# SBUF arenas placed at the weights' remainder by 256, and GpSimd making some low parts in the modulated layers

## The chip, the cores and the metric

The kernel runs on one core of one Trainium2 chip. The metric is the device time of one execution in microseconds, the median of several. The core has TensorE (PE, with its weight loads shown as PEld), VectorE (DVE), ScalarE (ACT), GpSimd (POOL) and SyncE (SP). PE, DVE, ACT and POOL read and write SBUF, PE writes to PSUM alone, and POOL reaches no PSUM. Each engine works through its own queue in order; they meet by semaphores.

## What is computed

Two transformer blocks stand one behind the other, 256 tokens of width 1024, all in float32. The first has a feed-forward layer, a mixer (windowed attention beside a causal convolution), a second feed-forward layer and a gated embedding. The second has three layers whose normalised input is scaled and shifted by vectors made from a condition `c`, and these three are the ones that the second part of the change touches:

```python
def second_block(x, c, w_ada, b_ada, g_pre, g_post, ...):
    mods = (silu(c) @ w_ada + b_ada)           # sh1, sc1, gt1, sh2, sc2, gt2, sh3, sc3, gt3
    h = rmsnorm_2(x, g_pre[0]) * (1 + sc1) + sh1
    x = x + 0.5 * gt1 * rmsnorm_2(swiglu_2(h, w_gu1, w_dn1), g_post[0])
    h = rmsnorm_2(x, g_pre[1]) * (1 + sc2) + sh2
    y = token_mixer(h, w_in, ...)
    x = x + gt2 * rmsnorm_2(y, g_post[1])
    h = rmsnorm_2(x, g_pre[2]) * (1 + sc3) + sh3
    x = x + 0.5 * gt3 * rmsnorm_2(swiglu_2(h, w_gu2, w_dn2), g_post[2])
```

`swiglu` is `(silu(h @ Wg) * (h @ Wu)) @ Wdown` with 2816 hidden columns. There are four such layers in the program: f0 and f1 in the first block, f2 and f3 in the second. The three modulated layers are called f2, mix2 (the token mixer) and f3.

## The kernel before

**Products.** A float32 product is made of three fast ones: each operand is split into a high part (rounded to `float32r`) and a low part (the rest), and `hi*hi + hi*lo + lo*hi` is accumulated in PSUM. Of the weights ACT makes the high part `w_hi` (L634) and DVE the low part `w_lo` (L1150). Of the activations the stationary tiles are `a_hi`/`a_lo` (also `b_hi`/`b_lo`) of shape 128 x 8 chunks x 256 tokens, and in the down projections `hid_hi`/`hid_lo`, 128 x 22 chunks x 256.

**Weights.** SP loads them in units of 512 KB into a ring of eight (`raw`); a slot is loaded again when PE's semaphore `used` says that the unit was used. ACT and DVE split the units two ahead of what PE needs.

**Places in SBUF.** `place` gives a tile its address, either the next free one or a given base, so that tiles of different stages share an arena. ARENA2 (from 148896) holds the tables of the modulation, the convolution's spectrum and the mixer's operands; ARENA (from 173568) holds `hid_hi`, `hid_lo`, `h`, `sg`, `hid`, and in other stages the convolution's `u_hi`, `u_lo`, `ys_hi` and more. In bytes within a partition, with the remainder by 256:

| tiles | before | after |
|---|---|---|
| `raw`, `w_lo`, `w_hi`, `x`, `a_hi`, `a_lo`, `b_hi`, `b_lo`, `GT`, `const`, `ft_hi` | 128 | 128 |
| `kd`, `shift` | 160 | 160 |
| ARENA2: `ada`, `acc_m`, `fi_hi`, `fi_lo`, `spec`, `qa`, `ka`, `va`, `qb`, `kb`, `vb` | 160 | 128 |
| ARENA: `hid_hi`, `hid_lo`, `h`, `hid`, `u_hi`, `u_lo`, `ys_hi`, `qkv`, `gates` | 0 | 128 |

**Start of a modulated layer.** The 256 tokens are two tiles of 128. For the first tile DVE normalises `h` (L1214; in f2 L1216), PE turns it by eight transposes into PSUM (`turn_tile`, L2074), ACT scales and shifts each chunk into `shift` (L705), POOL copies `shift` to `a_hi` (L555: chunk 0, chunk 1, then three pairs of chunks), and DVE subtracts to get `a_lo` (chunks 0 and 1 at L1249 in `chunk_lo`, the three pairs at L1237 in `tile_lo`). PE then runs the first weight columns chunk by chunk, hi*hi, lo*hi and hi*lo (L2056, L2057, L2058 in `first_cols`), and waits in `tile_ready` for the low part of each chunk. After three of the four pairs of chunks (chunks 0 and 1, pair 1, pair 2) it turns the second tile, which needs the second tile's `h`. Of the second tile ACT makes the high parts and DVE the low parts.

**Order on DVE.** In `post_and_norm` DVE has, between the first tile's `h` and the second's, the layer before to finish for the second tile: `gated` (L1254), the root (L1183 to L1191), and two sums L1267 that make `x`; from `x` ACT takes the squares (L668), and a second root gives the second tile's `h`. The three `tile_lo` stand between these steps. In f2 they stand between the sums `emb_sum` (L1732).

**Order on POOL.** POOL issues DMAs (the `ada` weights of the modulation, `GT`, tables) and, at the three places, the five CASTs of `tile_hi`. Semaphores of this part: `shifted` (ACT to POOL), `first_hi`/`act_hi` (high part made), `first_lo`/`act_lo` (low part made).

**Feed-forward.** The down projection runs 22 units of weights in `row_unit` (L1973 in `row_half`), the first two in `first_down` (L2159) and in f2 the last four by halves (L1988 in `row_quarter`, also used with `a_hi` at the end of mix2). The convolution's products are at L2308 to L2310 and L2322 to L2324.

Of the kernel before, what the change touches and what calls it, by code (L numbers as in the profile page):

```python
# [17 lines left out]
F32 = mybir.dt.float32  # L18
# [7 lines left out]
P = 128  # L26
# [102 lines left out]
def two_blocks(nc, A, consts, out):  # L129
    ctx = ExitStack()  # L130
    with ctx:
# [57 lines left out]
        ys, _, _ = place("ys", [P, 2, 512], F32, KD0)  # L189
        ys_lo, _, _ = place("ys_lo", [P, 2, 512], F32R, KD0)  # L190

        ARENA2 = at[0]
        ada, ADA0, _ = place("ada", [P, 3, D])
        acc_m, ACC0, _ = place("acc_m", [P, 2, D])
# [13 lines left out]
        ysq, _, _ = place("ysq", [P, 2, 512], F32, ACC0)  # L208
        y3, _, _ = place("y3", [M3 + 1, 2, 512], F32, BROW0)
        y3_lo, _, _ = place("y3_lo", [M3 + 1, 2, 512], F32R, BROW0)  # L210
        ARENA = at[0] + 127 & ~127

        hid_hi, _, e = place("hid_hi", [P, FC, S], F32R, ARENA)
        hid_lo, _, e = place("hid_lo", [P, FC, S], F32R, e)
# [324 lines left out]
        def _(pool):  # L539
# [10 lines left out]
            def tile_hi(key):  # L550

                g = MODS[key]
                for c, n in ((0, 1), (1, 1), (2, 2), (4, 2), (6, 2)):
                    pool.wait_ge(sem("shifted"), KC * T * g + c + n)
                    pool.tensor_copy(a_hi[:, c:c + n, 0:P], shift[:, c:c + n, :]).then_inc(sem("first_hi" if c == 0 else "act_hi"), 1)  # L555

            def load_brow(g):
                if g >= 1:
# [70 lines left out]
        def _(act):  # L629
# [64 lines left out]
            def tile_hi(key, t, c0=0, c1=KC):  # L694

                n = group(key)
                for c in range(c0, c1, n):
                    act.wait_ge(sem("turned"), 8 * TURN[key] + 4 * t + (c + n) // 2)
                    dst = a_hi[:, c:c + n, t * P:(t + 1) * P]
                    if key in MODS:  # L700
                        g = MODS[key]
                        if t == 1:
                            act.wait_ge(sem("act_lo"), 8 * TURN[key] + (c + n) // 2)
                        for k in range(c, c + n):
                            act.activation(shift[:, k, :], turn_to(key, t, k), ACT.Identity, scale=modA[:, g, k:k + 1], bias=modB[:, g, k:k + 1])                               .then_inc(sem("shifted"), 1)  # L705
                            if t == 1 and c == 0:
                                act.wait_ge(sem("shifted"), KC * (T * g + t) + k + 1)
                                act.activation(dst[:, k, :], shift[:, k, :], ACT.Copy).then_inc(sem("first_hi" if k == 0 else "act_hi"), 1)
                        if t == 0 or c == 0:
                            continue  # L710
                        act.wait_ge(sem("shifted"), KC * (T * g + t) + c + n)
                        i = act.activation(dst, shift[:, c:c + n, :], ACT.Copy)
                    elif key in SCALE_ROW:
                        for k in range(c, c + n):
                            i = act.activation(dst[:, k - c, :], turn_to(key, t, k), ACT.Copy, scale=gain(key, k))
                    else:
                        i = act.activation(dst, turn_to(key, t, c, n).rearrange("p (c n) -> p c n", c=n), ACT.Copy)
                    i.then_inc(sem("act_hi"), n // 2)
# [426 lines left out]
        def _(dve):  # L1145
# [96 lines left out]
            def chunk_lo(key, t, c):  # L1242

                if c == 0:
                    dve.wait_ge(sem("first_hi"), T * MODS[key] + t + 1)
                else:
                    dve.wait_ge(sem("act_hi"), 8 * TURN[key] + 4 * t + 1)
                dst, hf = (v[:, c, t * P:(t + 1) * P] for v in (a_lo, a_hi))
                dve.tensor_tensor(dst, shift[:, c, :], hf.bitcast(F32), ALU.subtract).then_inc(sem("first_lo" if c == 0 else "act_lo"), 1)  # L1249

            def gated(key, t, n):

# [16 lines left out]
            def post_and_norm(prev, key, end):  # L1269

                biases = 4 * (POST[prev] - 1)
                dve.wait_ge(sem("pss_ready"), pss_at(prev, 0, 0))
                half_bias(0, biases + 1)
                gated(prev, 0, 0)
                dve.wait_ge(sem("pss_ready"), pss_at(prev, 0))
                gated(prev, 0, 1)
                post_root(prev, 0)
                post_sum(prev, 0, 0)
                post_sum(prev, 0, 1)
                dve.wait_ge(sem("ss_ready"), ss_at(key, 0, 0))  # L1280
                half_bias(2, biases + 2)
                w.to(end + 2)
                tile_root(key, 0)
                dve.wait_ge(sem("x_ready"), 4 * NORM[key] - 2)
                normalise(key, 0)
                dve.wait_ge(sem("pss_ready"), pss_at(prev, 1, 0))
                half_bias(1, biases + 3)
                gated(prev, 1, 0)
                chunk_lo(key, 0, 0)
                dve.wait_ge(sem("pss_ready"), pss_at(prev, 1))  # L1290
                gated(prev, 1, 1)
                chunk_lo(key, 0, 1)
                post_root(prev, 1)
                tile_lo(key, 0, 2, 4)
                post_sum(prev, 1, 0)
                tile_lo(key, 0, 4, 6)
                post_sum(prev, 1, 1)
                tile_lo(key, 0, 6)
                dve.wait_ge(sem("ss_ready"), ss_at(key, 1, 0))
                half_bias(3, biases + 4)  # L1300
                tile_root(key, 1)
                dve.wait_ge(sem("x_ready"), 4 * NORM[key])
                normalise(key, 1)
                w.to(end + 3)
                chunk_lo(key, 1, 0)
                chunk_lo(key, 1, 1)
                tile_lo(key, 1, 2)
# [440 lines left out]
            chunk_lo("f2", 0, 0)  # L1748
            chunk_lo("f2", 0, 1)
            emb_sum(1, 0)  # L1750
            tile_lo("f2", 0, 2, 4)
            emb_sum(1, 1)
            w.to(u_pg + KC + 2)
            tile_lo("f2", 0, 4)
            tile_root("f2", 1)
            dve.wait_ge(sem("x_ready"), 16)
            normalise("f2", 1)
# [163 lines left out]
        def _(pe):  # L1921
# [104 lines left out]
            def tile_ready(key, t, kc):  # L2026
                n = group(key)
                if key in MODS and kc == 0:
                    pe.wait_ge(sem("first_lo"), T * MODS[key] + t + 1)
                else:  # L2030
                    pe.wait_ge(sem("act_lo"), 8 * TURN[key] + 4 * t + (kc // n + 1) * n // 2)

# [29 lines left out]
            def turn_tile(key, src, t, c0=0, c1=KC):  # L2062

                n = group(key)
                for c in range(c0, c1, n):
                    of = c // 4 + 1
                    if key in SCALE_ROW:
                        pe.wait_ge(sem("x_ready"), 4 * (NORM[key] - 1) + 2 * t + of)
                    else:
                        pe.wait_ge(sem("h_ready"), 4 * MADE[key] + 2 * t + of)  # L2070
                    if t == 1 and n == 2:
                        pe.wait_ge(sem("act_lo"), 8 * TURN[key] + (c + n) // 2)
                    for k in range(c, c + n):
                        i = pe.transpose(turn_to(key, t, k), src[:, t, k * P:(k + 1) * P], ident)  # L2074
                    i.then_inc(sem("turned"), n // 2)
# [538 lines left out]
```

## Time and profile before

| | us |
|---|---|
| three runs, lowest, median, highest | 1362.04, 1363.2, 1363.61 |
| the profiled execution | 1363.09 |
| its span, first to last instruction | 1361.3 |
| PE busy | 1342.3 |
| DVE busy | 931.8 |
| ACT busy | 748.6 |
| POOL busy | 67.7 |

The page gives one execution. Busy times of PE count a matmul from its start to a modelled end, and these overlap; the distance between two starts tells the pace. The chain follows the work that ended last back through what released it. In the timelines a row is start in us, duration in us, engine, line, operation, out<-in, count, and in brackets the idle time before it with what ended it.

### The profile page before, as it was taken

The page shows a single profiled execution, that of the slowest core. Times are in us where ns is not written, and L with a number is a line of the kernel's source. Part 1 is how long each engine was busy: PE and PEld are TensorE (multiplying, and loading weights), DVE is VectorE, ACT ScalarE, POOL GpSimd, SP SyncE. Part 2 cuts the span into 40 slices and gives each one's busy share as a digit, 9 for nine tenths or more (in the row PEclk, how much of TensorE's full clock was granted, in tenths as well). Part 3 has the DMA queues.
Part 4 walks back from the last instruction along what each step waited for, and adds up shares of the span by engine and source line. Part 5 has one row for each costly group of instructions (what it writes and reads, how often), then busy time and mean ns, then how long its engine had stood idle before and what let it go on. Part 6 is the DMA issues. An engine that isn't in the chain of part 4 may idle for free.

```text
span 1361.3 us, 17145 instructions
## 1 busy us (share of the span) xinstructions
PE 1342.3 (99%) x6575; PEld 1114.1 (82%) x6575; DVE 931.8 (68%) x1337; ACT 748.6 (55%) x1169; POOL 67.7 (5%) x132
## 2 busy tenths in 40 slices
PE   9999999999999999999999999999999999999998
PEld 6888888888888888878788887789988888688886
DVE  6777857856666777877767786678866456755453
ACT  6444448567865545446744444765457664744452
POOL 3100100000000000100000010100000000000000
PEclk9999999999999999999999999999999999999999
DMA  9888866533366778875577885655543355555652
GB/s 282 294 263 276 306 192 190 169 118 101 106 234 194 224 254 267 291 276 162 172 244 249 273 293 142 202 171 158 169 139 112 107 173 166 170 185 185 185 187 78
DMA packets 167056, 270.87 MB, mean 199 GB/s; under 512 B 14242, under 2 KB 114826, under 8 KB 166976
## 3 DMA queue, kind: packets, MB, share of 16 engines
q1 hardware_dynamic: 154240, 226.66, 52.6%
q0 software_dynamic: 12576, 43.06, 9.4%
q8 instruction: 52, 0.85, 0.2%
q14 instruction: 28, 0.23, 0.1%
q10 hardware_dynamic: 160, 0.07, 0.0%
HBM read 268.66 MB, written 1.05 MB: 198 GB/s over the span
## 4 chain that ended last, share of the span: by engine, by line
PE 93%; DVE 4%; DMA 1%; ACT 1%; issue 1%; POOL 0%; SPq 0%; DVEq 0%; ACTq 0%
PE ps L1973 25%; PE ps L1938 16%; PE ps L1940 16%; PE ps L1939 15%; PE ps L2159 2%; PE ps L1952 1%; PE ps L1953 1%; PE ps L1954 1%; PE ps L2170 1%; PE ps L2056 1%; PE ps L2058 1%; PE ps L2057 1%; PE ps L2476 1%; PE ps L1988 1%; PE ps L2074 1%; DMA raw<-in_ffn_wgu_dram 1%
## 5 line engine op out<-in xcount | busy, mean ns | idle before, releaser
L1150 DVE TENSOR_TENSOR w_lo<-raw,w_hi 128x1024 fp32r<-128x1024 f32 (+2 forms) x431 | 514.9, 1215 | 256.8 <-ACT w_hi L634 255.5
L634 ACT ACTIVATE w_hi<-raw 128x1024 fp32r<-128x1024 f32 (+2 forms) x431 | 448.0, 1054 | 337.0 <-DMA raw<-in_ffn_wgu_dram 89.0
L1938 PE MATMUL ps<-w_hi,a_hi 128*128 128x512 f32 (+1 forms) x976 | 390.6, 400 | 1.2 <-DVE w_lo L1150 0.9
L1940 PE MATMUL ps<-w_hi,a_lo 128*128 128x512 f32 (+1 forms) x976 | 379.6, 389 | 0.0
L1939 PE MATMUL ps<-w_lo,a_hi 128*128 128x512 f32 (+1 forms) x976 | 378.4, 388 | 0.0
L1940 PEld LDWEIGHTS ps<-w_hi,a_lo 128*128 128x128 f32 x976 | 183.2, 188 | 39.0
L1938 PEld LDWEIGHTS ps<-w_hi,a_hi 128*128 128x128 f32 x976 | 183.6, 188 | 36.2 <-DVE w_lo L1150 1.3
L1939 PEld LDWEIGHTS ps<-w_lo,a_hi 128*128 128x128 f32 x976 | 183.8, 188 | 34.7
L1973 PE MATMUL ps<-w_hi,hid_hi 128*128 128x512 f32 x300 | 95.2, 398 | 0.0
L1973 PE MATMUL ps<-w_lo,hid_hi 128*128 128x512 f32 x300 | 94.3, 395 | 0.0
L1973 PE MATMUL ps<-w_hi,hid_lo 128*128 128x512 f32 x300 | 94.2, 395 | 0.0
L1413 DVE SCALAR_TENSOR_TENSOR acc_m<-ada,csil,acc_m 128x1024 f32<-128x1024 f32 x63 | 80.7, 1281 | 4.7 <-DMA ada<-in_w_ada_dram 1.0
L1973 PEld LDWEIGHTS ps<-w_hi,hid_lo 128*128 128x128 f32 x300 | 56.4, 188 | 13.4
L1973 PEld LDWEIGHTS ps<-w_lo,hid_hi 128*128 128x128 f32 x300 | 56.4, 188 | 13.4
L1973 PEld LDWEIGHTS ps<-w_hi,hid_hi 128*128 128x128 f32 x300 | 55.5, 188 | 12.3
L547 POOL DMA_DIRECT2D ada<-in_w_ada_dram x72 | 38.3, 531 | 440.0 <-DVE acc_m L1413 274.9
L1952 PE MATMUL ps<-a_hi,w_hi 128*128 128x256 f32 x160 | 45.9, 287 | 0.0
L1973 PE MATMUL ps<-w_hi,a_hi 128*128 128x512 f32 x144 | 45.3, 396 | 0.5 <-DVE a_lo L1346 0.5
L1954 PE MATMUL ps<-a_lo,w_hi 128*128 128x256 f32 x160 | 45.3, 283 | 0.0
L1953 PE MATMUL ps<-a_hi,w_lo 128*128 128x256 f32 x160 | 45.3, 283 | 0.0
L801 ACT ACTIVATE hid_hi<-ps 128x512 fp32r<-128x512 f32 x44 | 26.0, 591 | 34.8 <-PE ps L2170 34.8
L1973 PE MATMUL ps<-w_lo,a_hi 128*128 128x512 f32 x144 | 44.4, 390 | 0.0
(430 smaller groups left out, 1655.8 us busy)
## 6 DMA issues: line engine op xcount, KB each, us to landing
raw<-in_ffn_wgu_dram SPq DMA_DIRECT2D x176, 256.0 KB, 4.0
raw<-in_w_in_dram SPq DMA_DIRECT2D x88, 512.0 KB, 3.6
raw<-in_w_gu_dram SPq DMA_DIRECT2D x176, 256.0 KB, 3.2
ada<-in_w_ada_dram POOLq DMA_DIRECT2D x72, 512.0 KB, 5.4
raw<-in_ffn_wdown_dram SPq DMA_DIRECT2D x44, 512.0 KB, 4.6
raw<-in_w_dn_dram SPq DMA_DIRECT2D x44, 512.0 KB, 4.3
raw<-in_w_in_dram SPq DMA_DIRECT2D x36, 256.0 KB, 3.0
raw<-in_w_out_dram SPq DMA_DIRECT2D x16, 512.0 KB, 3.8
```

The source lines that it names most:

```text
L547: pool.dma_start(ada[:, i % 3, :], w_ada[k, :, m * D:(m + 1) * D]).then_inc(sem(f"ada_landed{i % 3}"), 16)
L634: act.activation(w_hi[:, u % RING, 0:nk * n], raw[:, u % RING, 0:nk * n], ACT.Copy).then_inc(hi_ready, 1)
L1150: dve.tensor_tensor(w_lo[:, u % RING, 0:nk * n], raw[:, u % RING, 0:nk * n], w_hi[:, u % RING, 0:nk * n].bitcast(F32), ALU.subtract).then_ ...
L1413: ins = dve.scalar_tensor_tensor(acc_m[:, m % 2, :], ada[:, i % 3, :], csil[:, k:k + 1], acc_m[:, m % 2, :], ALU.mult, ALU.add)
L1938: pe.matmul(dst(t)[:, 0:n], a[0], slot(u, w_hi, kk, n), start=kc == 0, stop=False)
L1939: pe.matmul(dst(t)[:, 0:n], a[0], slot(u, w_lo, kk, n), start=False, stop=False)
L1940: i = pe.matmul(dst(t)[:, 0:n], a[1], slot(u, w_hi, kk, n), start=False, stop=kc == KC - 1)
L1952: pe.matmul(dst, hi, a_hi[:, kc, :], start=kc == 0 and q % 2 == 0, stop=False, skip_group_check=True)
L1953: pe.matmul(dst, lo, a_hi[:, kc, :], start=False, stop=False, skip_group_check=True)
L1954: i = pe.matmul(dst, hi, a_lo[:, kc, :], start=False, stop=kc == KC - 1, skip_group_check=True)
L1973: i = pe.matmul(ps[:, bank + 2 * t + n, :], a[x_], slot(u, w_, 0, D, 512 * n, 512 * (n + 1)), start=kc == 0 and x_ == 0 and w_ is w_hi, st ...
L2159: i = pe.matmul(ps[:, 2 * t + n, :], a[x_], slot(u + k, w_, 0, D, 512 * n, 512 * (n + 1)), start=k == 0 and x_ == 0 and w_ is w_hi, stop=F ...
```

## The change

Two things are done. **The arenas:** the start of ARENA2 is moved up to the next address with the remainder of `raw` by 256, and so is ARENA, which before was rounded up to a multiple of 128. **The low parts:** in `tile_hi` of POOL each of the three pairs' CASTs is followed by a `tensor_tensor` on POOL that makes the pair's `a_lo`. A new semaphore `pair_lo` counts both (six for each layer): POOL waits on it for its own CAST, PE waits on it in `tile_ready` and `turn_tile`, ACT in the second tile's `tile_hi`. The three `tile_lo` calls of the first tile leave `post_and_norm` and the start of f2 on DVE. `act_hi` and `act_lo` keep their totals by steps of 4.

```diff
@@ -189,6 +189,7 @@
         ys, _, _ = place("ys", [P, 2, 512], F32, KD0)
         ys_lo, _, _ = place("ys_lo", [P, 2, 512], F32R, KD0)
 
+        at[0] += (RAW0 - at[0]) % 256
         ARENA2 = at[0]
         ada, ADA0, _ = place("ada", [P, 3, D])
         acc_m, ACC0, _ = place("acc_m", [P, 2, D])
@@ -208,7 +209,7 @@
         ysq, _, _ = place("ysq", [P, 2, 512], F32, ACC0)
         y3, _, _ = place("y3", [M3 + 1, 2, 512], F32, BROW0)
         y3_lo, _, _ = place("y3_lo", [M3 + 1, 2, 512], F32R, BROW0)
-        ARENA = at[0] + 127 & ~127
+        ARENA = at[0] + (RAW0 - at[0]) % 256
 
         hid_hi, _, e = place("hid_hi", [P, FC, S], F32R, ARENA)
         hid_lo, _, e = place("hid_lo", [P, FC, S], F32R, e)
@@ -552,7 +553,10 @@
                 g = MODS[key]
                 for c, n in ((0, 1), (1, 1), (2, 2), (4, 2), (6, 2)):
                     pool.wait_ge(sem("shifted"), KC * T * g + c + n)
-                    pool.tensor_copy(a_hi[:, c:c + n, 0:P], shift[:, c:c + n, :]).then_inc(sem("first_hi" if c == 0 else "act_hi"), 1)
+                    pool.tensor_copy(a_hi[:, c:c + n, 0:P], shift[:, c:c + n, :]).then_inc(sem("first_hi" if c == 0 else "act_hi" if c == 1 else "pair_lo"), 1)
+                    if n == 2:
+                        pool.wait_ge(sem("pair_lo"), 6 * g + c - 1)
+                        pool.tensor_tensor(a_lo[:, c:c + n, 0:P], shift[:, c:c + n, :], a_hi[:, c:c + n, 0:P].bitcast(F32), ALU.subtract)                            .then_inc(sem("pair_lo"), 1)
 
             def load_brow(g):
                 if g >= 1:
@@ -699,13 +703,15 @@
                     dst = a_hi[:, c:c + n, t * P:(t + 1) * P]
                     if key in MODS:
                         g = MODS[key]
-                        if t == 1:
-                            act.wait_ge(sem("act_lo"), 8 * TURN[key] + (c + n) // 2)
+                        if t == 1 and c == 0:
+                            act.wait_ge(sem("act_lo"), 8 * TURN[key] + 1)
+                        elif t == 1:
+                            act.wait_ge(sem("pair_lo"), 6 * g + c)
                         for k in range(c, c + n):
                             act.activation(shift[:, k, :], turn_to(key, t, k), ACT.Identity, scale=modA[:, g, k:k + 1], bias=modB[:, g, k:k + 1])                               .then_inc(sem("shifted"), 1)
                             if t == 1 and c == 0:
                                 act.wait_ge(sem("shifted"), KC * (T * g + t) + k + 1)
-                                act.activation(dst[:, k, :], shift[:, k, :], ACT.Copy).then_inc(sem("first_hi" if k == 0 else "act_hi"), 1)
+                                act.activation(dst[:, k, :], shift[:, k, :], ACT.Copy).then_inc(sem("first_hi" if k == 0 else "act_hi"), 1 if k == 0 else 4)
                         if t == 0 or c == 0:
                             continue
                         act.wait_ge(sem("shifted"), KC * (T * g + t) + c + n)
@@ -1246,7 +1252,7 @@
                 else:
                     dve.wait_ge(sem("act_hi"), 8 * TURN[key] + 4 * t + 1)
                 dst, hf = (v[:, c, t * P:(t + 1) * P] for v in (a_lo, a_hi))
-                dve.tensor_tensor(dst, shift[:, c, :], hf.bitcast(F32), ALU.subtract).then_inc(sem("first_lo" if c == 0 else "act_lo"), 1)
+                dve.tensor_tensor(dst, shift[:, c, :], hf.bitcast(F32), ALU.subtract).then_inc(sem("first_lo" if c == 0 else "act_lo"), 1 if c == 0 or t == 0 else 4)
 
             def gated(key, t, n):
 
@@ -1291,11 +1297,8 @@
                 gated(prev, 1, 1)
                 chunk_lo(key, 0, 1)
                 post_root(prev, 1)
-                tile_lo(key, 0, 2, 4)
                 post_sum(prev, 1, 0)
-                tile_lo(key, 0, 4, 6)
                 post_sum(prev, 1, 1)
-                tile_lo(key, 0, 6)
                 dve.wait_ge(sem("ss_ready"), ss_at(key, 1, 0))
                 half_bias(3, biases + 4)
                 tile_root(key, 1)
@@ -1748,10 +1751,8 @@
             chunk_lo("f2", 0, 0)
             chunk_lo("f2", 0, 1)
             emb_sum(1, 0)
-            tile_lo("f2", 0, 2, 4)
             emb_sum(1, 1)
             w.to(u_pg + KC + 2)
-            tile_lo("f2", 0, 4)
             tile_root("f2", 1)
             dve.wait_ge(sem("x_ready"), 16)
             normalise("f2", 1)
@@ -2027,6 +2028,8 @@
                 n = group(key)
                 if key in MODS and kc == 0:
                     pe.wait_ge(sem("first_lo"), T * MODS[key] + t + 1)
+                elif key in MODS and t == 0 and kc >= 2:
+                    pe.wait_ge(sem("pair_lo"), 6 * MODS[key] + kc // 2 * 2)
                 else:
                     pe.wait_ge(sem("act_lo"), 8 * TURN[key] + 4 * t + (kc // n + 1) * n // 2)
 
@@ -2068,7 +2071,9 @@
                         pe.wait_ge(sem("x_ready"), 4 * (NORM[key] - 1) + 2 * t + of)
                     else:
                         pe.wait_ge(sem("h_ready"), 4 * MADE[key] + 2 * t + of)
-                    if t == 1 and n == 2:
+                    if key in MODS and t == 1 and c >= 2:
+                        pe.wait_ge(sem("pair_lo"), 6 * MODS[key] + c)
+                    elif t == 1 and n == 2:
                         pe.wait_ge(sem("act_lo"), 8 * TURN[key] + (c + n) // 2)
                     for k in range(c, c + n):
                         i = pe.transpose(turn_to(key, t, k), src[:, t, k * P:(k + 1) * P], ident)
```

What stands in the queues shows more than the diff. **POOL, at the start of f2.** `ada`, `brow` are modulation tables, `shift` the scaled chunks. Before:

```order
L547 DMA ada<-in_w_ada_dram 128x1024 x18
L561 DMA brow<-in_b_ada_dram 1x16x64
L555 CAST a_hi<-shift 128x128 x2
L555 CAST a_hi<-shift 128x2x128 x3
L547 DMA ada<-in_w_ada_dram 128x1024 x21
```

After:

```order
L548 DMA ada<-in_w_ada_dram 128x1024 x18
L565 DMA brow<-in_b_ada_dram 1x16x64
L556 CAST a_hi<-shift 128x128 x2
L556 CAST a_hi<-shift 128x2x128
L559 ISA
L559 TENSOR_TENSOR a_lo<-shift,a_hi 128x2x128
L556 CAST a_hi<-shift 128x2x128
```

Behind each of the three pairs' CASTs a TENSOR_TENSOR has come (CAST and TENSOR_TENSOR go on in turn for pairs 2 and 3, and in the same way in mix2 and f3), and ahead of the program's first TENSOR_TENSOR, behind the first pair's CAST, one instruction ISA; mix2 and f3 have none.

**DVE, at the start of mix2** (f3 is the same), from the end of the root of the layer before to the second tile's. `prs` is that root, `rt` its scratch. Before:

```order
L1191 RECIPROCAL prs<-rt 128x1
L1237 TENSOR_TENSOR a_lo<-shift,a_hi 128x2x128
L1267 SCALAR_TENSOR_TENSOR x<-h,prs,x 128x512
L1237 TENSOR_TENSOR a_lo<-shift,a_hi 128x2x128
L1267 SCALAR_TENSOR_TENSOR x<-h,prs,x 128x512
L1237 TENSOR_TENSOR a_lo<-shift,a_hi 128x2x128
L1195 TENSOR_SCALAR root_bias<-first_half 128x1
L1183 SCALAR_TENSOR_TENSOR rt<-ss,root_bias 128x1
```

After (the same calls have other line numbers):

```order
L1197 RECIPROCAL prs<-rt 128x1
L1273 SCALAR_TENSOR_TENSOR x<-h,prs,x 128x512 x2
L1201 TENSOR_SCALAR root_bias<-first_half 128x1
L1189 SCALAR_TENSOR_TENSOR rt<-ss,root_bias 128x1
L1191 RECIPROCAL rstd<-rt 128x1
```

The three `a_lo` instructions are gone from between and behind the two sums, which now follow each other directly. PE and ACT have the same instructions in the same order as before and wait on other semaphores.

## Rows read from the trace of the kernel before

**Rows 1.** The page, part 1 (busy us, share, instructions) and part 4 (chain).
```profile
PE 1342.3 (99%) x6575; PEld 1114.1 (82%) x6575; DVE 931.8 (68%) x1337; ACT 748.6 (55%) x1169; POOL 67.7 (5%) x132
PE 93%; DVE 4%; DMA 1%; ACT 1%; issue 1%; POOL 0%; SPq 0%; DVEq 0%; ACTq 0%
```

**Rows 2.** List of waits of PE: us in total, times, longest.
```profile
PE ps L2074 <- DVE h L1214: 3.4, 3, 1.4
PE ps L2056 <- DVE a_lo L1237: 2.0, 3, 0.7
```

**Rows 3.** Timeline of PE, L1988: first and last of 48, two stages.
```profile
838.68 0.40 PE L1988 MATMUL ps<-w_hi,hid_hi 128*128 128x512 f32 x1
849.59 0.39 PE L1988 MATMUL ps<-w_hi,hid_lo 128*128 128x512 f32 x1
1150.35 0.39 PE L1988 MATMUL ps<-w_hi,a_hi 128*128 128x512 f32 x1
1161.01 0.39 PE L1988 MATMUL ps<-w_hi,a_lo 128*128 128x512 f32 x1
```

**Rows 4.** Views of one line: count, ns min/median/max, first and last start.
```profile
L1973 PE MATMUL ps<-w_hi,hid_hi x300: 387/393/477, 142.0 to 1351.1; 128*128 128x512 f32 x150
L1973 PE MATMUL ps<-w_hi,a_hi x144: 387/389/497, 365.8 to 1149.2; 128*128 128x512 f32 x144
L2308 PE MATMUL ps<-u_hi,ft_hi x12: 390/392/431, 257.0 to 309.6; 128*128 128x512 f32 x8, 128*64 128x512 f32 x4
```

**Rows 5.** Timeline of POOL in layer f2.
```profile
659.36 0.40 POOL L555 CAST a_hi<-shift 128x256 fp32r<-128x256 f32 x1 [0.24 <-ACT shift L705]
660.75 0.95 POOL L555 CAST a_hi<-shift 128x256 fp32r<-128x256 f32 x1 [0.19 <-ACT shift L705]
```

**Rows 6.** Timeline of PE and DVE in layer f2.
```profile
660.98 0.47 PE L2056 MATMUL ps<-w_hi,a_hi 128*128 128x512 f32 x1
663.25 0.47 PE L2056 MATMUL ps<-w_hi,a_hi 128*128 128x512 f32 x1 [0.65 <-DVE a_lo L1237]
663.68 0.17 DVE L1185 RECIPROCAL rstd<-rt 128x1 f32<-128x1 f32 x1 [0.17 <-ACT rt L649]
664.87 1.09 PE L2074 MATMUL ps<-const,h 128*128 128x128 f32 x8
```

**Rows 7.** DMA issues: queue, count, size, median us to landing.
```profile
prow<-in_b_ada_dram POOLq DMA_DIRECT2D x3, 8.0 KB, 4.2
GT<-in_g_post_dram POOLq DMA_DIRECT2D x3, 512.0 KB, 6.3
grow<-in_ple_norm_dram POOLq DMA_DIRECT2D x1, 512.0 KB, 6.9
```

**Rows 8.** Windows: stretch, busy of PE, PEld, DVE, ACT, POOL, granted clock, DMA.
```profile
1355.00:1359.70 4.70, 0.22 (x1) 0.00 (x0) 3.04 (x8) 0.98 (x3) 0.00 (x0) 1.00 0.32 121
1359.80:1361.30 1.50, 0.00 (x0) 0.00 (x0) 0.00 (x0) 0.00 (x0) 0.00 (x0) 0.50 0.42 160
```

**Rows 9.** Timeline of PE at the program's start.
```profile
1.20 3.60 PE L2080 MATMUL ps<-maskD,identb 128*128 128x512 bf16 x8 [1.20 <-DVE maskD L1590]
5.38 1.89 PE L2080 MATMUL ps<-maskD,identb 128*128 128x512 bf16 x8
```

**Rows 10.** Timeline of POOL and DVE in layer mix2.
```profile
853.10 0.46 POOL L555 CAST a_hi<-shift 128x256 fp32r<-128x256 f32 x1 [0.45 <-ACT shift L705]
853.21 0.35 DVE L1183 SCALAR_TENSOR_TENSOR rt<-pss,root_bias 128x1 f32<-128x1 f32 x1
854.44 0.42 DVE L1237 TENSOR_TENSOR a_lo<-shift,a_hi 128x256 fp32r<-128x256 f32 x1
854.78 0.88 DVE L1267 SCALAR_TENSOR_TENSOR x<-h,prs,x 128x512 f32<-128x512 f32 x1
855.93 0.74 DVE L1267 SCALAR_TENSOR_TENSOR x<-h,prs,x 128x512 f32<-128x512 f32 x1
857.53 0.16 DVE L1183 SCALAR_TENSOR_TENSOR rt<-ss,root_bias 128x1 f32<-128x1 f32 x1 [0.47 <-ACT h L668]
```

## The prediction

> **What bounds the kernel now.** I read the page's busy row and its chain first: TensorE (PE) is busy 99% of the span, and 93% of the chain of work that ended last is PE [rows 1]. So time is won in two ways only: by a shorter distance from one matmul to the next, or by the removal of one of PE's few waits. In the list of PE's waits two rows belong to the places that the change touches, with three waits each: for `h`, 3.4 us in all and 1.4 the longest, and for `a_lo` of a pair, 2.0 us in all [rows 2].
>
> Then I looked at the distance between matmuls, which a pipelined matmul's duration hides. One line, L1988, runs in two stages with the same ring of weights and the same order; only the stationary tile differs. With `hid_hi` and `hid_lo` 48 matmuls start from 838.68 to 849.59, that is 10.91/47 = 232.1 ns each; with `a_hi` and `a_lo` 48 start from 1150.35 to 1161.01, that is 10.66/47 = 226.8 ns [rows 3]. L1973 shows the same in its median durations, 393 ns with `hid` and 389 ns with `a` [rows 4]. By the table of places `raw`, `w_lo`, `w_hi` and `a` start 128 bytes above a multiple of 256, `hid` at a multiple of 256.
>
> **Part 1, the arenas.** With ARENA at the weights' remainder `hid` stands 128 above a multiple of 256, as `a` does. The matmuls with `hid` are 22 chunks x 2 tiles x 2 halves x 3 products x 4 feed-forward layers = 1056, all with PE as the bound: 1056 x 5.3 ns = 5.6 us less. The convolution's 72 matmuls of 512 columns (six lines x12, such as L2308, whose moving `u_hi` stands at remainder 0) have a median like that of `hid`, 392 ns [rows 4], and both of their sides come to 128: 72 x 5.3 ns = 0.4 us less. Of ARENA2's tiles (160 to 128) PE reads only operands of GLA and fox, in shapes for which the trace has no such pair of stretches: 0. Bounds for part 1: 0, if the remainder is not the cause, and -6.5. I take **-6.0**, by L1988, the only line that has both. Late next in the down projections would be a weight chunk; but DVE is busy 68% of the span [rows 1], the ring holds eight chunks, and a chunk's twelve matmuls only go from 2.79 to 2.72 us, so nothing takes the gain back.
>
> The Trainium skill speaks against this part: "SBUF — State Buffer", section "SBUF: two separate sides", says that on the engines' side only the port pair shared by VectorE and GpSimd causes contention, and that PE never waits on anyone. By that the sum of part 1 would be 0. The two stretches of one line differ all the same [rows 3]; I go by them and keep the page as a rival.
>
> **Part 2, GpSimd's low parts.** Nine DVE instructions go (three in each of three layers, 0.42 us such as L1237 [rows 10]); POOL gets nine TENSOR_TENSOR, each behind its own CAST and a wait for it. The diff does not show, but the order of POOL's queue does, one new row, ISA, ahead of the first TENSOR_TENSOR and behind the first pair's CAST in layer f2.
> A TENSOR_TENSOR on POOL is not in the trace. Its bounds: 0.40 us, the CAST of as many elements from one operand, and 0.95, POOL's longest CAST [rows 5]; I take 0.65 for two operands, near the middle. From a signal to POOL's start I take 0.24 us, as between ACT and the CAST [rows 5].
>
> *Layer f2.* Before, PE starts pair 1 at 660.98, pair 2 at 663.25 after 0.65 us of waiting for `a_lo`, and turns the second tile at 664.87, behind a DVE root that itself waited for ACT at 663.68 [rows 6]. ACT's work does not move, so an earlier low part saves at most 0.2 us: PE would wait for `h` instead. The new ISA row decides. If it costs nothing, f2 gives -0.2. If it loads code, it begins behind the CAST, at 659.36 + 0.40 = 659.76 [rows 5]. In POOL's queue behind it stand the low part of pair 1, the CASTs of pairs 2 and 3 and their low parts; PE stands at its wait for pair 1, in order, with nothing else to do, and ACT and DVE wait for PE's second tile. The nearest rows are transfers that POOL's queue starts: 4.2 us to landing for `prow` with 8 KB, 6.3 for `GT`, 6.9 for `grow` [rows 7]. Bounds: 0, and two fetches one after the other. I take 6.3, from the upper rows, since code must also be put in place after it has landed. Pair 1 is then ready at 659.76 + 6.3 + 0.65 = 666.7; PE starts 0.1 later, does two pairs in 12 x 0.227 = 2.7 us (pair 2 follows pair 1 by 1.3 us, in time) and turns the second tile at 669.5 instead of 664.87: +4.6 us. And PE has stood idle for 5.8 us. At the end of the span the granted clock is still 1.00 (2.4 GHz) in 1355.0 to 1359.7, where PE runs for 0.22 us at the start only, and 0.50 (1.2 GHz) from 1359.8 [rows 8]; idleness of this size can lower it. At the program's start eight matmuls from 1.20 took 3.60 us and the next eight, from 5.38, 1.89 [rows 9]: to come back from the low level costs about 1.7 us. **f2: +6.3**, bounds -0.2 and +10.5 (worked out below).
>
> The Trainium skill has a price for this: "GPSIMD Engine Reference", section 2.1 "Instruction dispatch", says that the first call to a freshly loaded kernel pays about 6 us (5.95 measured) with no instruction of its own in the profile. No run here shows it. By it f2 would be +5.9 and the time 1362.6.
>
> *Layers mix2 and f3*, without the ISA row. PE's longest wait there is the 1.4 us for `h` of the second tile [rows 2]. The chain to `h` runs through DVE: a root, two sums L1267 at 854.78 and 855.93, squares on ACT, a root. Two low parts lie inside it, one of them L1237 at 854.44 [rows 10]; the third stands where DVE waits for ACT anyway. Without the two the second sum would end about 0.8 us sooner. Against this, POOL and DVE hinder each other: L1183 takes 0.35 us beside a CAST and ends with it (853.21 + 0.35 and 853.10 + 0.46), 0.16 alone; L1267 takes 0.88 and 0.74 [rows 10]. Three POOL instructions of 0.65 us that each hold DVE up once cost 1.95 against 3 x 0.42 saved: +0.7. Between -0.8 and +0.7 I take -0.2 for each layer, **-0.4** together, since DVE will be first in some of the cases. The new waits of PE and ACT on `pair_lo` for the second tile cost nothing here: the third low part is due at 853.10 + 3 x (0.40 + 0.24 + 0.65) = 857.0, before `h`. The DMAs behind POOL's new work (`ada` after f2, `glam` after mix2) are 1 to 2 us later, and what reads them comes many us behind.
>
> **Sum**, against the profiled execution (1363.09 us with a span of 1361.3; the median is 1363.2, the same): -6.0 + 6.3 - 0.4 = -0.1, that is **1363 us**. The two parts cancel. The range of this case alone: a load of 4.2 us, with no fall of the clock, makes f2 +2.5 and the time 1359.2; one of 8 us makes it +8.0 and 1364.7.
>
> **Rivals.**
> *Faster: the code is in place and the ISA row costs nothing.* For it: POOL's CASTs run at once, 0.24 us behind ACT [rows 5], so not all of its code has to be fetched at first use. Against: the row stands there, and the kernel before has none. Then -6.0 - 0.2 - 0.4 = -6.6: 1356.5 us.
> *Slower: the load is two fetches, one behind the other* (where it lies, then the code): 4.2 + 6.3 = 10.5 us. Pair 1 is ready at 670.9, the second tile turns 8.8 us late, with the clock 10.5: 1363.09 - 6.4 + 10.5 = 1367.2 us. This decides from a load of some 9 us on, where f2 loses 2.7 us more than the 6.4 gained elsewhere. For it: POOL's transfers need 4.2 us even for 8 KB [rows 7]. Against: few transfers are under way while PE stands.
> *The change does not do what it says: the remainder is not the cause.* Part 1 is 0 and the time 1363.09 + 6.3 - 0.4 = 1369.0 us. For it speaks the page on SBUF above. Against it, one line with two distances [rows 3].
>
> **How the numbers follow.** Chances: forecast 57%, free ISA row 24%, two fetches 12%, remainder without effect 5%, others 2%. A measurement tells 0.2%, 2.7 us, from no change. Faster by more than that are the free row and the forecast's lower edge (a load under 5 us), 0.27; slower by more are two fetches, the remainder without effect and part of the others, 0.18; 0.55 lies within. Since both signs hold much, the range for 8 in 10 runs from the free row, 1356, to the two fetches, 1367; the likeliest case's own is 1359 to 1365.
>
> **What would show it.** Part 1: L1973 and L1988 with `hid` at a distance of 227 ns and medians of 389 ns; wrong if they stay at 232 and 393. Part 2, f2: a hole in POOL between the first pair's CAST and its TENSOR_TENSOR, and one of the same length in PE between chunk 1 and pair 1; a granted clock under 1.00 behind it; the second tile turned near 668, which is 664.87 + 6.3 less the 3.2 that two down projections and the convolution have gained by then. Mix2 and f3: the 1.4 us for `h` changed by less than 0.8. If the hole is missing the time is near 1356; if it is longer than 9 us, over 1366.

## The result, and the profile after

The changed kernel takes 1355.85 us (median of four, 1354.85 to 1356.6) against 1363.12 for the kernel before (four, 1362.04 to 1363.61): ratio 0.9947, 95% interval 0.993 to 0.9965. That is 7.3 us less, just under the lower edge of the range, where the prediction had said no change. The profiled execution took 1354.85 us with a span of 1353.0. In the experiments below a run far above the rest of its set (2247.07 us at a granted clock of 0.556 in experiment 1) is left out of the figures.

The page of the changed kernel, part 1, and two rows of its list of PE's waits (us in total, times, longest), which answer [rows 2]:

```profile
PE 1335.7 (99%) x6575; PEld 1114.0 (82%) x6575; DVE 932.1 (69%) x1328; ACT 750.2 (55%) x1169; POOL 76.3 (6%) x141
```

```profile
PE ps L2079 <- DVE h L1220: 3.0, 4, 1.2
...
PE ps L2059 <- POOL a_lo L559: 1.3, 3, 0.9
```

PE is busy 6.6 us less with the same 6575 matmuls, and these two rows of waits are 1.1 us shorter together (3.4 and 2.0 before). So most of the gain is pace. The timeline of the line that ran at two paces in [rows 3], now L1989, first and last of 48, and one row of the down projections' line (count, ns min/median/max):

```profile
833.42 0.39 PE L1989 MATMUL ps<-w_hi,hid_hi 128*128 128x512 f32 x1
...
844.08 0.39 PE L1989 MATMUL ps<-w_hi,hid_lo 128*128 128x512 f32 x1
...
1144.50 0.39 PE L1989 MATMUL ps<-w_hi,a_hi 128*128 128x512 f32 x1
...
1155.15 0.39 PE L1989 MATMUL ps<-w_hi,a_lo 128*128 128x512 f32 x1
```

```profile
L1974 PE MATMUL ps<-w_hi,hid_hi x300: 388/389/482, 141.4 to 1342.9; 128*128 128x512 f32 x150
```

With `hid` the distance is 10.66/47 = 226.8 ns (232.1 before), with `a` 226.6. L1974's median fell from 393 to 389 ns [rows 4].

Layer f2, where the prediction had put a hole. POOL's timeline, and the view of its new line:

```profile
654.98 0.40 POOL L556 CAST a_hi<-shift 128x256 fp32r<-128x256 f32 x1 [0.25 <-ACT shift L711]
655.47 1.05 POOL L559 TENSOR_TENSOR a_lo<-shift,a_hi 128x256 fp32r<-128x256 f32 x1
...
657.41 1.58 POOL L559 TENSOR_TENSOR a_lo<-shift,a_hi 128x256 fp32r<-128x256 f32 x1
...
659.41 0.74 POOL L559 TENSOR_TENSOR a_lo<-shift,a_hi 128x256 fp32r<-128x256 f32 x1
```

```profile
L559 POOL TENSOR_TENSOR a_lo<-shift,a_hi x9: 731/742/1581, 655.5 to 1162.8; 128x256 fp32r<-128x256 f32 x9
L559 POOLq MODIFY_POOL_CONFIG  x2: 11/11/11, 655.3 to 655.4; - x2
```

There is no hole. The ISA row appears as two MODIFY_POOL_CONFIG of 11 ns on POOL's queue, and the first TENSOR_TENSOR starts 0.09 us behind the end of its CAST. PE and DVE in the same place, and a window of it (busy of PE, PEld, DVE, ACT, POOL, then the granted clock):

```profile
655.04 0.47 PE L2059 MATMUL ps<-w_hi,a_hi 128*128 128x512 f32 x1 [1.00 <-DVE a_lo L1255]
...
659.13 0.47 PE L2059 MATMUL ps<-w_hi,a_hi 128*128 128x512 f32 x1 [0.85 <-POOL a_lo L559]
...
660.94 1.09 PE L2079 MATMUL ps<-const,h 128*128 128x128 f32 x8 [0.18 <-DVE h L1220]
```

```profile
659.50 0.67 DVE L1193 SCALAR_TENSOR_TENSOR rt<-rt,rstd 128x1 f32<-128x1 f32 x1
```

```profile
655.00:660.00 5.00, 4.08 (x16) 2.86 (x17) 4.22 (x7) 4.92 (x10) 4.76 (x6) 1.00 0.08 27
```

The clock stays at 1.00 (2.4 GHz), and so it does from 660 to 665. From the first chunk's matmul to the turn of the second tile f2 takes 660.94 - 655.04 = 5.90 us. From here on this stretch stands for each of the three layers. Its two ends, in the kernel before (mix2, then f3) and in the changed kernel:

```profile
852.64 0.47 PE L2056 MATMUL ps<-w_hi,a_hi 128*128 128x512 f32 x1 [0.67 <-DVE a_lo L1249]
859.39 0.87 PE L2074 MATMUL ps<-const,h 128*128 128x128 f32 x6 [1.40 <-DVE h L1214]
...
1164.99 0.47 PE L2056 MATMUL ps<-w_hi,a_hi 128*128 128x512 f32 x1 [0.67 <-DVE a_lo L1249]
1171.40 0.87 PE L2074 MATMUL ps<-const,h 128*128 128x128 f32 x6 [1.03 <-DVE h L1214]
```

```profile
847.23 0.47 PE L2059 MATMUL ps<-w_hi,a_hi 128*128 128x512 f32 x1 [0.67 <-DVE a_lo L1255]
853.54 1.09 PE L2079 MATMUL ps<-const,h 128*128 128x128 f32 x8 [1.19 <-DVE h L1220]
...
1158.62 0.47 PE L2059 MATMUL ps<-w_hi,a_hi 128*128 128x512 f32 x1 [0.67 <-DVE a_lo L1255]
1164.87 1.09 PE L2079 MATMUL ps<-const,h 128*128 128x128 f32 x8 [1.15 <-DVE h L1220]
```

| chunk 0 to second turn, us | f2 | mix2 | f3 | sum |
|---|---|---|---|---|
| before | 5.46 | 6.75 | 6.41 | |
| after | 5.90 (+0.44) | 6.31 (-0.44) | 6.25 (-0.16) | -0.16 |

(f2 before: its first chunk started at 659.42, its turn is in [rows 6].) From the first to the last matmul with `hid`, the four down projections are 1.35, 2.07, 1.45 and 1.70 us shorter, in all 6.6.

### The profile page after: what moved, and what is told of

It reads as the page before. It is cut to its first block, busy times and chain, and to the rows that moved or that the text cites. A ratio compares the mean times of both kernels' runs of the same rounds, so it can differ in the third digit from the quotient of the medians.

```text
span 1353.0 us, 17153 instructions
## 1 busy us (share of the span) xinstructions
PE 1335.7 (99%) x6575; PEld 1114.0 (82%) x6575; DVE 932.1 (69%) x1328; ACT 750.2 (55%) x1169; POOL 76.3 (6%) x141
## 3 DMA queue, kind: packets, MB, share of 16 engines
HBM read 268.66 MB, written 1.05 MB: 199 GB/s over the span
## 4 chain that ended last, share of the span: by engine, by line
PE 93%; DVE 3%; ACT 2%; DMA 1%; issue 1%; DVEq 0%; SPq 0%; POOL 0%; ACTq 0%
PE ps L1974 25%; PE ps L1939 16%; PE ps L1941 16%; PE ps L1940 16%; PE ps L2164 2%; PE ps L1953 1%; PE ps L2175 1%; PE ps L1954 1%; PE ps L1955 1%; PE ps L2059 1%; PE ps L2481 1%; PE ps L2061 1%; PE ps L2060 1%; PE ps L2079 1%; PE ps L2248 1%; PE ps L2232 1%
## 5 line engine op out<-in xcount | busy, mean ns | idle before, releaser
L1974 PE MATMUL ps<-w_hi,hid_hi 128*128 128x512 f32 x300 | 93.5, 393 | 0.0
L1974 PE MATMUL ps<-w_lo,hid_hi 128*128 128x512 f32 x300 | 92.5, 390 | 0.0
L1974 PE MATMUL ps<-w_hi,hid_lo 128*128 128x512 f32 x300 | 92.5, 390 | 0.0
L1974 PEld LDWEIGHTS ps<-w_lo,hid_hi 128*128 128x128 f32 x300 | 56.3, 188 | 11.9
L1974 PEld LDWEIGHTS ps<-w_hi,hid_lo 128*128 128x128 f32 x300 | 56.3, 188 | 11.8
L1974 PEld LDWEIGHTS ps<-w_hi,hid_hi 128*128 128x128 f32 x300 | 55.4, 188 | 10.8
L1974 PE MATMUL ps<-w_hi,a_hi 128*128 128x512 f32 x144 | 45.3, 396 | 0.5 <-DVE a_lo L1349 0.5
L1974 PE MATMUL ps<-w_lo,a_hi 128*128 128x512 f32 x144 | 44.4, 390 | 0.0
L1974 PE MATMUL ps<-w_hi,a_lo 128*128 128x512 f32 x144 | 44.4, 390 | 0.0
```

What stands on the lines that cost most here:

```text
L1974: i = pe.matmul(ps[:, bank + 2 * t + n, :], a[x_], slot(u, w_, 0, D, 512 * n, 512 * (n + 1)), start=kc == 0 and x_ == 0 and w_ is w_hi, st ...
```

## Experiments

**1. The arenas alone.** The kernel before with

```diff
+        at[0] += (RAW0 - at[0]) % 256
         ARENA2 = at[0]
...
-        ARENA = at[0] + 127 & ~127
+        ARENA = at[0] + (RAW0 - at[0]) % 256
```

> The two arena lines of the change on the kernel before, low parts on VectorE as before. Theory 1 (the arenas carry the gain: the distance of the down projections' matmuls falls from 232.5 to 227 ns): down projections of f0, f1, f2, f3 together 6.0 us shorter, f2's start, mix2's and f3's starts unchanged within 0.1 us each, in all 1356.8 to 1357.5 us. Theory 2 (the shorter matmuls come from GpSimd's work, not from places): distance stays at 232.5 ns and the time at 1363. The changed kernel's start of f3 was 0.65 us shorter than before, 0.5 of that ahead of the first tile's h, where no low part is made; if this 0.5 us is also here, it is not part 2's.

Measured: 1356.01 us (median of five), ratio 0.9946 (0.9931 to 0.996). L1989's 48 matmuls with `hid`:

```profile
834.42 0.39 PE L1989 MATMUL ps<-w_hi,hid_hi 128*128 128x512 f32 x1
...
845.08 0.39 PE L1989 MATMUL ps<-w_hi,hid_lo 128*128 128x512 f32 x1
```

226.8 ns again, and the three layers take 5.45, 6.76 and 6.40 us, as before. The arenas alone carry the gain. The 0.5 us that the changed kernel gained ahead of f3's first tile are not here. From the end of mix2's last products to f3's first turn the traces of this study range from 1.61 to 2.65 us, with low parts on either engine; so the 0.5 us are put down to neither part.

**2. GpSimd's low parts alone**, arenas as before (the rest of the diff).

> GpSimd's low parts on the kernel before, arenas as before. Theory 1: the ISA row costs nothing; f2's start is 0.45 us longer (VectorE's root step is held by GpSimd's third low part), mix2's 0.3 shorter, f3's 0.2 to 0.65 shorter, down projections unchanged at 232.5 ns; 1362.5 to 1363.3 us. Theory on record (the ISA row is a load of some 6 us on the path of f2): 1369 us; the changed kernel's trace showed no hole, so this would need the arenas to hide it.

Measured: 1363.39 us, ratio 1.0002 (0.9993 to 1.0011). The layers take 5.90, 6.30 and 6.27 us, each as in the changed kernel; `hid` stays at 232.2. Part 2 is worth nothing that the time can show. This trace also lacks 0.57 us of f1's down projection that the trace of before has, so of the 6.6 us above only 6.0 are the arenas'.

**3. The ISA row with something to load.** The changed kernel and, some 60 us ahead of f2 on POOL's queue, where nothing waits for it:

```diff
             load_brow(2)
+            pool.memset(spare[:, 0:8], 0.0).then_inc(sem("wraw_cleared"), 1)
+            pool.wait_ge(sem("wraw_cleared"), 2)
+            pool.partition_broadcast(spare[:, 8:16], spare[0:1, 0:8], channels=P).then_inc(sem("wraw_cleared"), 1)
             tile_hi("f2")
```

 Theory 1 (the row costs nothing only because what it asks for is in place already): a hole of 4 to 8 us between the first pair's CAST and the TENSOR_TENSOR in f2, the second tile turned 4 to 7 us later than in the changed kernel, 1360 to 1363 us. Theory 2 (the row never costs time, whatever is in place): no hole, 1355 to 1356.5 us.

Measured: 1363.62 us (one run, beside 1362.7 for the kernel before). POOL and PE in f2, and two windows (the clock stands behind POOL's busy time):

```profile
656.33 0.40 POOL L557 CAST a_hi<-shift 128x256 fp32r<-128x256 f32 x1 [0.24 <-ACT shift L715]
663.48 0.71 POOL L560 TENSOR_TENSOR a_lo<-shift,a_hi 128x256 fp32r<-128x256 f32 x1 [6.74 <-issue]
```

```profile
656.39 0.47 PE L2063 MATMUL ps<-w_hi,a_hi 128*128 128x512 f32 x1 [1.01 <-DVE a_lo L1259]
...
664.34 0.77 PE L2063 MATMUL ps<-w_hi,a_hi 128*128 128x512 f32 x1 [6.31 <-POOL a_lo L560]
...
669.37 1.04 PE L2083 MATMUL ps<-const,h 128*128 128x128 f32 x8
```

```profile
658.20:664.20 6.00, 0.00 (x0) 0.00 (x0) 2.39 (x7) 3.79 (x7) 0.72 (x2) 0.84 0.01 2
664.40:669.00 4.60, 4.60 (x11) 3.63 (x12) 0.00 (x0) 0.00 (x0) 1.94 (x4) 0.50 0.00 0
```

This is what the prediction described. The same row on the same place now holds POOL for 6.74 us, PE stands for 6.31, the clock falls to 0.50 (1.2 GHz), and the matmuls behind it run at 0.43 us. f2 takes 669.37 - 656.39 = 12.98 us, 7.1 more than in the changed kernel and 7.5 more than before. The broadcast had a hole of its own, 8.98 us behind its row. So the same ISA row costs 6.7 us behind the broadcast and nothing without it: the 0.09 us between CAST and TENSOR_TENSOR stand in the same way in mix2 of the changed kernel, which has no such row:

```profile
847.70 0.45 POOL L556 CAST a_hi<-shift 128x256 fp32r<-128x256 f32 x1 [0.46 <-ACT shift L711]
```

The clock's part can be read here too. The twelve matmuls from 664.34 to the turn at 669.37 took 5.03 us, against 12 x 0.227 = 2.7 at the full clock, so 2.3 us. The prediction had taken 1.7 from the start of the program [rows 9], a place for which the profile shows no low clock.

**4. Who has to stand where.** Four runs that move `hid` or all else. First, the kernel before with everything 128 bytes higher, but ARENA still rounded to 128, so that `hid` lands at 128 and the weights, `a` and `b` at 0:

```diff
-        at = [nc.sbuf_base + 31 & ~31]
+        at = [(nc.sbuf_base + 31 & ~31) + 128]
```

> The kernel before with its first tile and everything behind it 128 bytes higher; ARENA is rounded up to a multiple of 128 as before and lands at remainder 128 by 256. So weights and a, b stand at remainder 0 and hid at 128: each has the other's place of before, and they still differ by 128. Theory 1 (what counts is that the stationary tile and the weights have the same remainder): a at 227 ns, hid at 232.5 ns, time 1363 within 1.5 us. Theory 2 (what counts is that the stationary tile stands at remainder 128): a and b at 232.5 ns, some 3800 matmuls x 5.3 ns = 20 us more, hid at 227, 5.6 less: 1377 us. Theory 3 (what counts is that the weights stand at 128): all at 232.5, 1383 us.

Measured: 1361.92 us, ratio 0.9999 (0.9989 to 1.0009).

```profile
837.46 0.40 PE L1988 MATMUL ps<-w_hi,hid_hi 128*128 128x512 f32 x1
...
848.37 0.39 PE L1988 MATMUL ps<-w_hi,hid_lo 128*128 128x512 f32 x1
...
1149.19 0.39 PE L1988 MATMUL ps<-w_hi,a_hi 128*128 128x512 f32 x1
...
1159.84 0.39 PE L1988 MATMUL ps<-w_hi,a_lo 128*128 128x512 f32 x1
```

`a` at 0 against weights at 0: 226.6 ns. `hid` at 128 against weights at 0: 232.1. So for these matmuls it is not the place of either tile that counts; they have to agree.

Then the changed kernel with ARENA 64 and 32 bytes higher (`... % 256 + 64`, `+ 32`), and the kernel before with ARENA at the weights' remainder by 256 but not by 512 (384 against 128):

```diff
-        first_half = keep("first_half", [P, 4])
-        root_bias = keep("root_bias", [P, 4])
+        first_half = place("first_half", [P, 4], F32, 229152)[0]
+        root_bias = place("root_bias", [P, 4], F32, 229184)[0]
...
-        ARENA = at[0] + 127 & ~127
+        ARENA = at[0] + (RAW0 - at[0]) % 256
```

> The changed kernel with ARENA 64 bytes higher: hid at remainder 192, weights at 128, 64 apart. Theory 1a (remainders have to be the same): hid at 232 ns, 1361.5 us. Theory 1b (hid has only to stand off a multiple of 256, or off 128 apart): hid at 227, 1356 us. A value between would say that the cost grows with the distance.

> The changed kernel with ARENA 32 bytes higher: hid at remainder 160, 32 from the weights' 128. At 64 apart the distance was 233.3 ns, at 128 apart 232.5, at 0 apart 227. Theory 1 (any difference by 256 costs the same): 232 to 234 ns, 1361.5 us. Rival (blocks of 64 bytes count, and 32 is within one): 227 ns, 1356 us.

> The kernel before with ARENA 128 bytes lower (two 16-byte tiles moved to the end to make room): hid at 384 by 512 and weights at 128 by 512, that is the same remainder by 256 and another by 512. Theory 1 by 256: hid at 227 ns, down projections 6 us shorter, 1357.3 us. Theory 1 by 512: hid at 232.5 ns, 1363 us.

Measured: 1361.9, 1364.13 and 1356.8 us (one run each). The same 48 matmuls, in this order:

```profile
838.05 0.40 PE L1989 MATMUL ps<-w_hi,hid_hi 128*128 128x512 f32 x1
...
849.02 0.39 PE L1989 MATMUL ps<-w_hi,hid_lo 128*128 128x512 f32 x1
```

```profile
840.07 0.40 PE L1989 MATMUL ps<-w_hi,hid_hi 128*128 128x512 f32 x1
...
851.04 0.40 PE L1989 MATMUL ps<-w_hi,hid_lo 128*128 128x512 f32 x1
```

```profile
833.91 0.39 PE L1989 MATMUL ps<-w_hi,hid_hi 128*128 128x512 f32 x1
...
844.57 0.39 PE L1989 MATMUL ps<-w_hi,hid_lo 128*128 128x512 f32 x1
```

10.97/47 = 233.4 ns at 64 apart, 233.4 at 32 apart, 226.8 at 256 apart. Each of the tried differences by 256 that isn't zero (32, 64, 128) costs 5 to 7 ns, and 256 costs nothing. (The 2.2 us between the first two times are not put down to ARENA: at 20 us into the program, ahead of any use of `hid`, PE of the second is already 2.2 us behind PE of the first.)

**5. What f2 lost.** In the changed kernel DVE's root step L1193 takes 0.67 us in f2 and ends with GpSimd's third low part (659.50 + 0.67, 659.41 + 0.74). To see whether this or the late second pair is f2's 0.44 us, GpSimd's third low part waits until the second tile's `h` has begun:

```diff
                         pool.wait_ge(sem("pair_lo"), 6 * g + c - 1)
+                        if key == "f2" and c == 6:
+                            pool.wait_ge(sem("h_ready"), 4 * MADE[key] + 3)
```

> The changed kernel; in layer f2 alone GpSimd's third low part also waits until the first half of the second tile's h is made, so that it no longer runs beside VectorE's root. Theory 1 (f2's 0.44 us are the root step that GpSimd's third low part holds, 0.67 instead of 0.22 us): the root step takes 0.22 us again; from the first chunk's matmul to the turn of the second tile 5.5 to 5.6 us instead of 5.90; the third pair's own low part comes later, which may give some of it back behind the turn. Rival (f2's 0.44 us are the second pair's low part, for which TensorE waited 0.85 us): still 5.90 us.

Measured: 1355.5 us (one run). The root step, then PE's first chunk, second pair and turn:

```profile
660.54 0.22 DVE L1195 SCALAR_TENSOR_TENSOR rt<-rt,rstd 128x1 f32<-128x1 f32 x1
```

```profile
656.08 0.47 PE L2061 MATMUL ps<-w_hi,a_hi 128*128 128x512 f32 x1 [1.01 <-DVE a_lo L1257]
...
660.18 0.47 PE L2061 MATMUL ps<-w_hi,a_hi 128*128 128x512 f32 x1 [0.84 <-POOL a_lo L561]
...
661.63 0.82 PE L2081 MATMUL ps<-const,h 128*128 128x128 f32 x6
```

The step is 0.22 us again and the turn comes at 5.55 us, while the second pair's wait is the same. So the root step held by GpSimd makes 0.35 of the 0.44; the second pair is next, since the turn now follows its matmuls at once. Part of it is given back: the late third pair then holds the last of the turn's transposes. Against the kernel before, matmul by matmul, the layer has lost 0.39 us at 3 us behind the turn (0.44 in the changed kernel), and 0.25 from 6 us behind it on (0.50 in the changed kernel). So about half of the loss is won back, too little to be seen in one run's time.

**6. A better version.** f2's low parts back on DVE (`tile_lo` in its old places, `pair_lo` for mix2 and f3 alone):

> The changed kernel with layer f2's three low parts back on VectorE; GpSimd makes them in mix2 and f3 only. Theory 1 (in f2 GpSimd's third low part holds VectorE's root step, 0.67 instead of 0.22 us, and so the second tile's h): f2's start 0.45 us shorter than in the changed kernel, all else the same, 0.4 to 0.5 us below it. Rival (f2's loss comes from the second pair's low part, 1.58 us on GpSimd, for which TensorE waited 0.85 us): the same gain in time, but VectorE's root step would then not end sooner against the first tile's. The first ISA row moves to mix2; no hole there.

Measured: 1355.77 us, ratio 0.9946 (0.9933 to 0.9959); f2 5.46, mix2 6.31, f3 6.28 us. The ISA row now stands in mix2, again without a hole. On top of it, the tiles that stood elsewhere than 128, with `onesr` and `kd` first aligned:

```diff
+        at[0] += (RAW0 - at[0]) % 256
         onesr = keep("onesr", [P, P], F32R)
...
+        at[0] += (RAW0 - at[0]) % 256
         kd, KD0, _ = place("kd", [P, GH * S])
```

> The kernel with f2's low parts on VectorE (dve_f2), and also onesr, identb, maskD (0), shift, kd, ys, ys_lo (160) moved to the weights' remainder 128; it takes no more room. The rule at work on the rest: 36 matmuls of the convolution's inverse and 12 with onesr at 227 instead of 230 to 235 ns, 0.2 us; GLA's 112 matmuls of qd and kd at 108 to 109 instead of 111.5 ns, 0.3 us. All in all 0.3 to 0.6 us below dve_f2, 1355.2 to 1355.5. Rival (only matmuls of 512 columns against the weights feel it): those distances stay and the time is dve_f2's.

Measured: 1355.54 us, ratio 0.9948 (0.9934 to 0.9961). The inverse of the convolution comes to 229.9, 229.9 and 228.6 ns in its three lines (232.8, 234.4, 230.8 in the changed kernel), the second line with `onesr` to 227.7 (232.2). GLA's 112 matmuls of `qd` and `kd` keep their distance of 111.5 ns. One of these lines goes beyond the rule: `ys_hi` and `fi_hi` agree in the changed kernel already, and yet their line stands at 232.8 ns there; it came down, to 229.9, only in this run, which moves `ys_lo`, whose products stand between its own.

Neither version can be told from the changed kernel by its time.

## Why the prediction was wrong, point by point

**Part 1, the arenas: right.** -6.0 forecast, -6.1 measured, with distances and medians as named; the mechanism is the one forecast. That the sum fits so closely is in part luck. The down projections gave 6.0 instead of 5.6 (6.6 less the 0.57 that the trace of before lost in f1 for another reason; 5.1 to 6.5 ns a matmul in the four stages, against the 5.3 of one line), and the convolution gave 0.1 instead of 0.4.
By the sentence of the Trainium skill ("SBUF — State Buffer", "SBUF: two separate sides") that PE never waits on anyone the prediction had named 0. The traces show a cost all the same, 226.8 against 232.1 ns for one line, but experiment 4 ties it to the places of PE's own two operands, not to another engine.
The small term was mis-sized for a reason. "Both of their sides come to 128" was wrong for `ys_lo`, which lies on `kd`'s place at 160. Before, `fi` lay at 160 too, and the two agreed. The change took them apart: its line, in the kernel before, the changed one and the one of experiment 6 with all aligned:

```profile
L2323 PE MATMUL ps<-ys_lo,fi_hi x8: 387/390/393, 281.5 to 343.2; 128*128 128x512 f32 x8
```

```profile
L2328 PE MATMUL ps<-ys_lo,fi_hi x8: 395/398/399, 279.6 to 341.3; 128*128 128x512 f32 x8
```

```profile
L2333 PE MATMUL ps<-ys_lo,fi_hi x8: 389/389/389, 279.5 to 341.1; 128*128 128x512 f32 x8
```

There agreement was lost, and the line's mean distance rose from 228.6 to 235.2 ns; with agreement it is 226.9.

**Part 2, f2: the step that failed.** It was "I take 6.3" for the ISA row, between bounds of 0 and two fetches. The row cost nothing: no hole, 0.09 us between CAST and TENSOR_TENSOR, and the term of +6.3 for f2 came to +0.44. The size of a load was about right: experiment 3 shows 6.74 us on POOL, 6.31 on PE and the clock at 0.50, 7.5 us in all against the 6.3 of the sum. What failed is the decision that there was anything to load. The rival "free ISA row" gave 1356.5, and with what f2 lost (+0.44 instead of -0.2, 0.35 of it by the held root step) it is 1357.1. I had weighed that "the row stands there, and the kernel before has none", but a row that asks for code does not say whether that code has to be fetched. With no row of the trace on that side, 0.24 for the free row was too low, and the range's lower end, 1356, left only 0.5 us below that rival.
The Trainium skill ("GPSIMD Engine Reference", section 2.1 "Instruction dispatch") prices the first call to a *freshly loaded* kernel at 5.95 us. Experiment 3 is near that size (6.74 from the CAST's end); the changed kernel, where the first call cost nothing, shows that the condition is what has to be asked first.

**Part 2, mix2 and f3: right in sign; the size is in part luck.** -0.4 forecast, -0.60 measured (-0.44 and -0.16), though a TENSOR_TENSOR on POOL takes 0.74 us alone, 1.05 to 1.58 beside DVE (0.65 forecast, bounds 0.40 to 0.95). The chain that the prediction weighed, up to the end of the second sum, is shorter by 0.13 in mix2 and 0.16 in f3 (from chunk 0: 4.03 us before in both, 3.90 and 3.87 after), near the 0.2 forecast. In f3 that is all. In mix2 another 0.31 lies behind the sum: before, DVE stood idle for 0.51 us ahead of the RECIPROCAL of its root, which starts 0.45 us behind the end of ACT's part of the root; after, it starts 0.09 us behind it. The RECIPROCAL of before, then the two sums and the RECIPROCAL of the changed kernel:

```profile
858.20 0.16 DVE L1185 RECIPROCAL rstd<-rt 128x1 f32<-128x1 f32 x1 [0.51 <-ACT rt L673]
```

```profile
849.23 1.90 DVE L1273 SCALAR_TENSOR_TENSOR x<-h,prs,x 128x512 f32<-128x512 f32 x2
852.31 0.16 DVE L1191 RECIPROCAL rstd<-rt 128x1 f32<-128x1 f32 x1
```

That step had not been asked about, and what held it is open. In f2 the prediction had not asked what GpSimd does to the root, only to the sums.

**What stays open.** 6.1 and 0.16 make 6.3, the medians differ by 7.3 with an interval of 4.8 to 9.5. The rest is within what single traces differ by for neither reason (up to 2.7 us at 20 us into the program, 1 us ahead of f3); its cause is open.

## What to carry to other kernels

Where TensorE is the bound, lay stationary and moving tiles of such products (`float32r`, 512 columns) at the same remainder by 256, compare the distances of one line that runs on differently placed tiles, and check both operands of every product: an arena that is moved to agree with one partner can leave another. An instruction that names code for GpSimd is to be priced first by whether the code is there already (here a PARTITION_BROADCAST ahead of it made the difference), and only then by the load, which on a path of TensorE costs the load and the time at the low clock behind it. Work given to an idle GpSimd is not free for VectorE: look for the short steps on the path that would stand beside it.

## What the runs showed of the hardware that was not expected

- The cost does not grow with the difference: 32 apart (233.4 ns) is no better than 128 apart (232.1). Which access waits the traces don't say.
- GLA's matmuls of 128 columns, at 111.5 ns from one to the next, do not change when `kd` goes from 160 to 128.
- GpSimd holds a VectorE step with two inputs and not one with one input. In mix2 of the changed kernel (POOL, then DVE):

```profile
848.24 0.74 POOL L559 TENSOR_TENSOR a_lo<-shift,a_hi 128x256 fp32r<-128x256 f32 x1
```

```profile
848.19 0.16 DVE L1191 RECIPROCAL prs<-rt 128x1 f32<-128x1 f32 x1
848.39 0.60 DVE L1193 SCALAR_TENSOR_TENSOR rt<-rt,prs 128x1 f32<-128x1 f32 x1
```

The RECIPROCAL, which starts 0.05 us ahead of the subtraction and runs beside it, takes its usual 0.16 us; the step with two inputs, 0.22 us alone, ends with it (848.99 and 848.98). The Trainium skill ("SBUF — State Buffer", "SBUF: two separate sides") describes such a lock between GpSimd and VectorE instructions with two SBUF inputs; these rows agree.
